# Residual rows turned on TensorE from the loaded frame, in place of a second load

## What was changed

TensorE multiplies, behind the keys of each block k, the block's 64 own columns (stride 2) with the identity, which puts 64 rows x 128 channels into PSUM bank 5; blocks 0 to 3 go to partitions 0 to 63, blocks 4 to 7 to partitions 64 to 127. ScalarE copies the bank to `res` once, ahead of its copy of the sums of squares. The load of `x_res` and its input are gone. The transposes of `q2`, which use the same bank, wait for the copy.

```diff
-                    sp.dma_start(res[:], x_res).then_inc(res_in, 16)
                     sp.dma_start(hf[:, 0:W], gain_ffn).then_inc(g_ffn_in, 16)
...
+            act.wait_ge(own_turned, 1)
+            act.activation(res[:], ps[:, QT_BANK], ACT.Copy).then_inc(res_done, 1)
             act.wait_ge(sq4_done, 1)
             act.wait_ge(x_own_done, 1)
             act.activation(sq4[:], ps[:, SQ4_BANK, 0:FRAME], ACT.Copy).then_inc(sq4_out, 1)
...
+            def own_rows(k):
+                b = k // KU * OWN
+                return pe.matmul(ps[b:b + OWN, QT_BANK, k % KU * P:(k % KU + 1) * P], kx[:, k, own_cols], ident[:], start=True, stop=True)
+
             for k in range(KD):
                 keys(k)
+                if k == 0:
+                    pe.wait_ge(ident_done, 1)
+                last = own_rows(k)
+            last.then_inc(own_turned, 1)
...
             values(0)
+            pe.wait_ge(res_done, 1)
             for j in range(2):
                 last = pe.transpose(ps[:, QT_BANK, j * P:(j + 1) * P], q2[:, j * P:(j + 1) * P], ident[:])
...
-            dve.wait_ge(res_in, 16)
+            dve.wait_ge(res_done, 1)
             for part in range(2):
...
-            "x_res": f(x[own].reshape(OWN, 2, W).transpose(1, 0, 2).reshape(P, W)),
```

More of the change, by code:

```diff
@@ L80, with block_program @@
 FIRST = [sum(GROUPS[:g]) for g in range(len(GROUPS))]
-def block_program(nc, keys_x, x_res, w_units, w_pool, sub_keysT, experts, gain_ffn, gain_fin, consts, att_consts, out):
+def block_program(nc, keys_x, w_units, w_pool, sub_keysT, experts, gain_ffn, gain_fin, consts, att_consts, out):
     ctx = ExitStack()
@@ L216, in block_program @@
         keys_in = sem("keys_in")
-        res_in = sem("res_in")
+        own_turned = sem("own_turned")
+        res_done = sem("res_done")
         g_ffn_in = sem("g_ffn_in")
@@ L1187 @@
     nc = bacc.Bacc("TRN2", target_bir_lowering=False, num_devices=1)
-    names = ["keys_x", "x_res", "w_units", "w_pool", "sub_keysT", "experts", "gain_ffn", "gain_fin", "consts", "att_consts"]
+    names = ["keys_x", "w_units", "w_pool", "sub_keysT", "experts", "gain_ffn", "gain_fin", "consts", "att_consts"]
     aps = [nc.dram_tensor(n, in_maps[0][n].shape, F32, kind="ExternalInput").ap() for n in names]
```

## The program it belongs to

```python
h = rmsnorm(x, norm_mix)
z = h @ w_in                               # q | k | v | p
mix = concat(dilated_attention(q, k, v), pool_mixer(p))
x = x + mix @ w_out                        # the residual: x itself, 64 own rows per core
hf = rmsnorm(x, norm_ffn)
x = x + peer(hf, ...)                      # 8 heads x 16 experts per token, rows of u and v gathered
return rmsnorm(x, norm_final)
```

## Baseline

| what | value |
|---|---|
| time, median of 3 | 296.44 us (295.69 to 296.49) |
| profiled execution, its own time | 295.01 us |
| its span, slowest core (7) | 293.3 us |
| spans of the eight cores | 286.9 to 293.3 us |
| PE / DVE / ACT / POOL busy | 68% / 60% / 19% / 32% |
| DMA, mean | 316 GB/s, 92.56 MB |
| chain that ended last | DMA 45%, PE 38%, DVE 5%, issue 4%, ACT 3%, POOL 3% |

### Profiler output for the unedited kernel

One profiled execution on the slowest core, in us unless ns is written; L12 is line 12 of the kernel. 1 busy time (PEld: TensorE's weight loads), 2 busy tenths in 40 slices (PEclk: granted clock), 3 DMA queues, 4 the chain that ended last, 5 costly groups with the idle time before them and its releaser, 6 DMA issues.

```text
span 293.3 us, 2714 instructions; the slowest of 8 cores (286.9 to 293.3 us)
## 1 busy us (share of the span) xinstructions
PE 200.8 (68%) x939; PEld 99.2 (34%) x939; DVE 174.7 (60%) x462; ACT 56.4 (19%) x121; POOL 94.3 (32%) x89
## 2 busy tenths in 40 slices
PE   8999999999898434842454263453566555599993
PEld 8996778786655101200110010110111011122321
DVE  2791898102498298969955469855545445455642
ACT  3542707310211720022000022000000000000031
POOL 1030593000066221783173332174323320173000
PEclk9988988899898875898597855597557755559997
DMA  7999999999679999999999999999999999999971
GB/s 186 307 325 343 324 348 337 341 340 342 230 231 280 308 345 340 344 334 337 340 335 349 336 331 333 339 333 335 335 350 341 334 340 321 353 337 339 309 253 37
DMA packets 14701, 92.56 MB, mean 316 GB/s; under 512 B 1760, under 2 KB 2144, under 8 KB 4576
## 3 DMA queue, kind: packets, MB, share of 16 engines
q0 software_dynamic: 9792, 67.11, 67.9%
q1 hardware_dynamic: 4752, 25.15, 26.0%
q10 hardware_dynamic: 144, 0.13, 0.1%
HBM read 92.13 MB, written 0.26 MB: 315 GB/s over the span
## 4 chain that ended last, share of the span: by engine, by line
DMA 45%; PE 38%; DVE 5%; issue 4%; ACT 3%; POOL 3%; POOLq 0%; DVEq 0%
DMA rows<-experts,idx 38%; DMA rows<-experts,half_idx 7%; PE ps L865 7%; PE ps L589 6%; PE ps L747 4%; POOL rows L444 3%; PE ps L707 3%; PE ps L640 2%; PE ps L642 2%; PE ps L641 2%; PE ps L580 2%; PE ps L765 2%; PE ps L680 1%; PE ps L618 1%; DVE diag L1076 1%
## 5 line engine op out<-in xcount | busy, mean ns | idle before, releaser
L865 PE MATMUL ps<-rows,diag 128*64 128x512 f32 x256 | 89.4, 832 | 83.5 <-DVE diag L1076 82.9
L436 POOL DMA_INDIRECT rows<-experts,idx x60 | 66.8, 1113 | 129.4 <-PE ps L865 87.0
L1061 DVE CUSTOM_DVE_ANT_0 rows<-rows,hf 128x1024 f32<-128x1024 f32 x64 | 77.5, 1223 | 51.1 <-DMA rows<-experts,idx 50.5
L865 PEld LDWEIGHTS ps<-rows,diag 128*64 128x64 f32 x256 | 19.6, 173 | 151.7 <-DVE diag L1076 119.0
L562 ACT ACTIVATE a_gelu<-a_dot,stat 128x2 f32<-128x2 f32 (+1 forms) x34 | 10.0, 295 | 147.5 <-DVE a_dot L1061 147.5
L1076 DVE TENSOR_SCALAR diag<-fold,a_gelu,gates 128x64 f32<-128x64 f32 x64 | 17.6, 336 | 14.2 <-ACT a_gelu L562 11.5
L856 PE MATMUL ps<-x,ident 128*128 128x512 f32 x32 | 17.7, 679 | 0.0
L444 POOL DMA_INDIRECT rows<-experts,half_idx x8 | 9.8, 1227 | 14.4 <-PE ps L865 12.5
L907 DVE TENSOR_TENSOR w_lo<-w_raw,w_hi 128x512 fp32r<-128x512 f32 x8 | 8.2, 1075 | 5.9 <-ACT w_hi L466 5.9
L640 PE MATMUL ps<-w_hi,x_hi 128*128 128x512 f32 x24 | 10.8, 450 | 0.0
L642 PE MATMUL ps<-w_hi,x_lo 128*128 128x512 f32 x24 | 10.2, 424 | 0.0
(11 more groups left out here) (174 smaller groups left out, 254.2 us busy)
## 6 DMA issues: line engine op xcount, KB each, us to landing
w_raw<-w_units SPq DMA_DIRECT2D x14, 1024.0 KB, 20.2
w_more<-w_units SPq DMA_DIRECT2D x4, 1024.0 KB, 14.9
kx<-keys_x SPq DMA_DIRECT2D x2, 904.0 KB, 11.8
kx<-keys_x SPq DMA_DIRECT2D x3, 452.0 KB, 7.2
skT<-sub_keysT SPq DMA_DIRECT2D x1, 1024.0 KB, 19.4
rows<-experts,idx POOLq DMA_INDIRECT x60, 28.5
att_sb<-att_consts SPq DMA_DIRECT2D x1, 320.0 KB, 22.9
kx<-keys_x SPq DMA_DIRECT2D x1, 256.0 KB, 3.1
```

The source lines that it names most:

```text
L436: pool.indirect_dma_start(rows[:, j % BUFS], None, experts, bass.IndirectOffsetOnAxis(ap=idx[:, j // TOPK, j % TOPK:j % TOPK + 1], axis=0) ...
L865: last = pe.matmul(ps[c * OWN:(c + 1) * OWN, 0], diag[:, g % DIAGS, i], rows[:, j % BUFS, D + c * W:D + (c + 1) * W], start=False, stop=j ...
L1061: dve.tensor_tensor_reduce(u, u, hf[:], 1.0, 0.0, ALU.mult, ALU.add, a_dot[:, j:j + 1]).then_inc(dots_done, 1)
```

## Timing with the edit

Change in run time: +1.0%.

| | before | after |
|---|---|---|
| median of 13 runs | 295.88 us (294.08 to 296.49) | 297.86 us (296.59 to 299.4) |
| ratio, 95% interval | | 1.0101 (1.0079 to 1.0124) |
| profiled execution, slowest core's span | 293.3 us | 297.7 us |
| first gather issued, cores 0 to 3 | 75.1 to 77.0 us | 78.0 to 78.6 us |
| HBM read | 92.13 MB | 91.87 MB |

By the ratio the kernel before stands at 297.86 / 1.0101 = 294.9 us, and the change costs 3.0 us (2.3 to 3.7).

The account below looks back on a forecast made before the run. The prediction took TensorE as the limit where the change acts: 296.4 us plus 2.0 us for eight products, the copy and removed load counting nothing, gave about 298.3 us, range 296.9 to 299.6.

Parts of the forecast that it names:

- work between the key blocks delays the end: TensorE at the keys: whatever is put between key blocks delays everything behind it; eight products, 2.0 us.
- the chain from the keys to the expert scores: TensorE is the limit, busy in all of 6.9 to 25 us, with no weight-load wait until the expert scores.
- the ScalarE copy to be free: ScalarE, idle 8.12 us before its sums-of-squares copy, can copy 512 columns meanwhile, at 0.49 us for 384.
- The wait ahead of the query transposes: TensorE's wait before the query transposes comes over 6 us after the ScalarE copy and is met.
- one product costs 0.25 us: Each own-row product between key blocks costs 0.25 us, from four 384-column float32 products in 2.96 us; eight make 2.0 us.
- 64-wide weight loads hide: At the own-row products, weight loads of 64 columns are expected to hide as the others do.
- the key products run without a gap: TensorE's key products run without a gap for 18.05 us.
- the removed load is worth nothing: The removed 0.26 MB load, 0.8 us at 330 GB/s, only lengthens the DMA gap (share 0.74) before the first gather.
- the gathers end as much later as they start: Gathers, a fixed volume at full rate, start 2.0 us later and end 2.0 us later.

Follow-up runs that it names:

- The two kernels whose first gather came 1.1 to 1.3 us later: The changed kernel with 128-wide own products, ratio 1.0015 (0.999 to 1.0041), and with all eight products behind the last key block, 1.002 (0.9996 to 1.0043).

## Afterwards

### Why the time came out as it did, and where the prediction failed

The cause: TensorE was the limit while it made the keys, and each of the eight own-row products that were put between the key blocks costs 0.58 us there (a block takes 2.66 us in place of 2.08 us). That is 4.6 us of TensorE, some 1.8 us of which fell, on core 3, into time that TensorE had lost before: 1.40 us of standing still for one block's rounded values, and some tenths in passes that took longer around it. The rest delays the queries (29.2 us against 26.1 us), the expert picks and the first gather (78.45 us against 75.33 us on core 3), and the time by 3.0 us, ratio 1.0101 (1.0079 to 1.0124). With the products alone added and the load kept, the ratio was 1.0103 (1.0052 to 1.0153).

**That work between the key blocks delays the end: right, but not all of it arrives.** With own products of 128-wide weights 1.9 us of work were put there, and the queries came 1.0 us later on core 3. TensorE was said to be the chain from the keys to the expert scores, and the ScalarE copy to be free. ScalarE waited 0.86 us for TensorE behind its copy of 0.60 us. The wait ahead of the query transposes was said to be met; no wait for it shows in the trace.

**That one product costs 0.25 us, and that 64-wide weight loads hide: wrong, and this is the step that failed.** The price was a third of a 384-column float32 product, taken from products whose weights are 128 wide like those beside them, on a core whose clock was 0.86 there; at full clock four of them took 2.58 us in place of 2.96 us, which would have made it 0.22 us. With 128-wide weights the own product in fact cost 0.24 us, and the ratio was 1.0015 (0.999 to 1.0041), no measurable loss. With 64-wide weights between 128-wide ones it costs 0.58 us: the product takes 0.37 us and the passes on both sides 0.1 us each. The same 64-wide products in one batch took 1.51 us for all eight, 0.19 us each, and the ratio was 1.002 (0.9996 to 1.0043). So more than half of the time added at the keys (0.34 of 0.58 us per product) was lost at the edges of shape, two per product, and was not work. At each edge on core 3 between 11 and 18 us the weight load started together with its product, where the loads of the key passes ran 0.17 us ahead of theirs. The Trainium skill, page "TensorEngine Tiling (Array Packing)", section "Key Properties", says: "Changing tiling mode (not just tile) drains the TensorE". The traces fit that; no row shows the mode itself. The Trainium skill, page "TensorE: Matmul & The Clock Gate", section "Step-by-step: what each phase is for", describes the running ahead: weight loads are pulled in front of matmuls in flight when the row groups don't conflict or the load goes to the background weight buffer. The 0.17 us agree with it.

**That the key products run without a gap: wrong for cores at full clock.** It was read from core 7, whose clock in the keys fell to 0.82 and which never waited. On core 3, at full clock, TensorE lost 1.8 us in all, 1.40 us of it in one wait, and that swallowed part of the 4.6 us.

**That the removed load is worth nothing: right in the result, but for a reason read from the same core 7.** There the DMA engines fell to 0.74 ahead of the first gather. On core 3 they were full (1.00, 337 GB/s), so the hole had not been there. With the load alone taken out the ratio was 1.001 (0.9983 to 1.0037). Nothing measured shows a gain from it, and what became of its 0.8 us is not shown.

**That the gathers end as much later as they start: about right for the change, open for small delays.** 3.1 us at the first gather of core 3, 3.0 us at the end by the ratio. The two profiled executions themselves lie further apart: core 3 ended 5.4 us later (293.5 against 288.1 us), and between 106 and 250 us it moved 333 GB/s against 337. That rate differs between the profiled executions of kernels with the same loss too (331 GB/s for the change, 335 for the products alone, as medians over the cores), so one pair of traces doesn't say where the end's 3.0 us come from. The two kernels whose first gather came 1.1 to 1.3 us later lost 0.4 and 0.6 us, with intervals that hold anything from no loss to 1.3 us. It would fit them that a short delay is partly covered by weights still being loaded (321 to 323 GB/s between 66 and 106 us, against 328), while a delay of 3 us opens a real hole (300 GB/s). This is argued from the traces, and the intervals don't settle it. Nor does the kernel with nineteen 128-wide products, which take the same 4.6 us of TensorE, at 1.0073 (1.0043 to 1.0103): it leaves open whether the 64-wide products cost in another way as well.

The forecast of 298.3 us was close to 297.86 us by luck, because errors cancelled: the products were priced too low (2.0 us in place of 4.6), time lost before took back 1.8 us, and the sum started from 296.4 us where the ratio points to 294.9 us. The loss forecast was 2.0 us (296.4 + 2.0 is 298.4, written as 298.3), the one measured 3.0 us.

### What to carry to other kernels

Before small products are put between the products of a saturated TensorE, compare the shapes of the weights: on the way from 128 to 64 columns and back this kernel lost 0.34 us per visit, more than the product's own work. Gather such products in one place, or pad their weights to the shape of their neighbours; either took the loss from 1.0% to 0.2%, with intervals that include none, here. Read gaps, waits and DMA slack from several cores, among them cores at full clock. Here core 7, at 0.82, had no wait in the keys, its neighbours at 0.81 to 0.83 had 0.4 to 1.1 us of them, and the cores at full clock or near it 0.2 to 2.1 us; the DMA slack ahead of the first gather was there on core 7 (0.74) and not on core 3 (1.00).

### What the runs showed of the hardware that was not expected

Twice as many weight columns were cheaper: an own product with 128-wide weights cost 0.24 us between key blocks, with 64-wide weights 0.58 us. A run of sixteen 64-wide instructions with 128 moving columns went at 1.51 / 16 = 0.09 us each, less than the 0.12 us estimated from 384-column products at a clock of 0.86 (0.11 us by the same products at full clock). A stretch without any wait at clock 0.82 (core 7) was nearly as long as one at full clock with waits: the queries started at 26.6 us on core 7 and at 26.12 us on core 3. And a VectorE operation of 0.36 us took 2.29 us beside a GpSimd operation that had begun 0.36 us before it (core 2 of the kernel with only the load taken out), and TensorE waited 1.56 us further on.
